# Two wide-and-narrow products in place of three, for the output units over 256 tokens

## What was changed

It concerns the O units over 256 tokens in five feed-forwards (two in each layer of the first block, and the last of the second block), all but the very last unit of each feed-forward (i = 3 of group 2), and the first three units of W_o in both layers.

- The high and low parts of an input become two halves of one tensor (`HH`, `FF`); the places in SBUF stay the same.
- In these units a block of high weights multiplies high and low input in one product of 512 columns. High x high lands in columns 0 to 255 of the bank, high x low in columns 256 to 511. The product of low weights with the high input, 256 columns, goes on top of the first half.
- DVE adds the first halves to the stream as before, drains, and adds the second halves (`low_pair`), and frees the banks only then.
- These units run in `halves`, tile by tile, also where there is a `ready` (i = 0 of a feed-forward's group, j = 0 of W_o).

```diff
+        HH = sb("HH", [P, 2, 2, C, T], F32R)
+        Hh, Hl = HH[:, 0], HH[:, 1]
...
+        FF = sb("FF", [P, 2, 2, C, T], F32R)
+        Fh, Fl = FF[:, 0], FF[:, 1]
...
+        def low_pair(u):
+            return ps[:, 2 * u.par:2 * u.par + 2, T:2 * T]
+        def summed_late(n, g, kind, i):
+            return n == T and kind == "O" and (g, i) != (2, 3)
...
+            def two_products(u, x, kc, t, kc_n=C):
+                w = slice(P * t, P * t + P)
+                nc.tensor.matmul(two(bank(u, t)), wh[:, u.par, kc, w], x(kc), start=(kc == 0), stop=False,
+                                 skip_group_check=True)
+                return nc.tensor.matmul(bank(u, t, T), wl[:, u.par, kc, w], x(kc)[:, 0], start=False, stop=(kc == kc_n - 1),
+                                        skip_group_check=True)
+            def halves(u, x, kc_n=C, ready=None):
+                for t in range(2):
+                    pe.wait_ge(lo_done, u.lo_done(t))
+                    if t == 0:
+                        pe.wait_ge(banks_free[u.par], u.banks_free())
+                    for kc in range(kc_n):
+                        if ready is not None and t == 0:
+                            ready(kc)
+                        mm = two_products(u, x, kc, t, kc_n)
+                    mm.then_inc(mm_done, 1)
+            def both_parts(buf, s=0):
+                return lambda kc: buf[:, :, s, kc, :]
...
-                            linear(u, part(Fh, n), part(Fl, n), n, held, ready if i == 0 else None)
+                            if summed_late(n, g, kind, i):
+                                halves(u, both_parts(FF), held, ready if i == 0 else None)
+                            else:
+                                linear(u, part(Fh, n), part(Fl, n), n, held, ready if i == 0 else None)
...
-                    linear(Unit(k + M_WO + j), part(Hh, T, 1), part(Hl, T, 1), T, ready=m_ready if j == 0 else None)
+                    if j < 3:
+                        halves(Unit(k + M_WO + j), both_parts(HH, 1), ready=m_ready if j == 0 else None)
+                    else:
+                        linear(Unit(k + M_WO + j), part(Hh, T, 1), part(Hl, T, 1), T)
...
-                            stt(x, pair(u), 0.25, x, ALU.mult, ALU.add).then_inc(banks_free[u.par], 1)
+                            ins = stt(x, pair(u), 0.25, x, ALU.mult, ALU.add)
+                            if summed_late(n, g, kind, i):
+                                dve.drain()
+                                ins = stt(x, low_pair(u), 0.25, x, ALU.mult, ALU.add)
+                            ins.then_inc(banks_free[u.par], 1)
```

More of the change, by code:

```diff
@@ L275, in build @@
         Xx, Xc = XX[:, 0], XX[:, 1]
[L276 to L279, removed]
+        hh_ctx_at = off[0] + 4 * C * T
+        hl_ctx_at = off[0] + 3 * 4 * C * T
+        HH = sb("HH", [P, 2, 2, C, T], F32R)
+        Hh, Hl = HH[:, 0], HH[:, 1]
         edges = sb("edges", [P, 7 * P], at=hl_ctx_at)
         fh_at = off[0]
-        Fh = sb("Fh", [P, 2, C, T], F32R)
-        fl_at = off[0]
-        Fl = sb("Fl", [P, 2, C, T], F32R)
+        fl_at = off[0] + 4 * 2 * C * T
+        FF = sb("FF", [P, 2, 2, C, T], F32R)
+        Fh, Fl = FF[:, 0], FF[:, 1]
         decay = sb("decay", [P, C, T], at=fh_at)
@@ L2155, in ffn @@
                                 add_modulation(*adding)
-                            add_gated(u, i, n, gate)
+                            add_gated(u, i, n, gate, summed_late(n, g, kind, i))
                         lo(u.later(2), 1)
@@ L2171, in add_tile, with add_gated @@
                 return ins
-            def add_gated(u, i, n, gate):
+            def add_gated(u, i, n, gate, in_halves=False):
                 dve.wait_ge(mm_done, u.mm_done(1))
@@ L2177, in add_gated @@
                     ins = add_tile(u, t, 2 * i + t, n, gate)
+                if in_halves:
+                    dve.drain()
+                    for t in range(2):
+                        x, kc = Xx[:, 2 * i + t, :], 2 * i + t
+                        ins = stt(x, low_pair(u)[:, t], gate(kc, 0), x, ALU.mult, ALU.add)
                 ins.then_inc(banks_free[u.par], 1)
```

## The computation

```python
def swiglu_ffn(h, w_in, w_out):
    g, u = jnp.split(h @ w_in, 2, axis=-1)
    return (jax.nn.silu(g) * u) @ w_out
...
x = x + 0.5 * swiglu_ffn(rms_norm(x, ffn1_norm[i]), ffn1_w_in[i], ffn1_w_out[i])
...
merged = jax.nn.sigmoid(ga + mb_a) * ya + jax.nn.sigmoid(gb + mb_b) * yb
x = x + merged @ w_o[i]
x = x + 0.5 * swiglu_ffn(rms_norm(x, ffn2_norm[i]), ffn2_w_in[i], ffn2_w_out[i])
```

## The kernel as it stood

| what | value |
|---|---|
| median of 3 runs | 3101.33 us (3100.0 to 3105.69) |
| span of the profiled execution | 3099.1 us |
| TensorE busy (matmuls) | 3049.1 us, 98% of the span |
| DVE busy | 2108.9 us, 68% |
| ACT busy | 1308.7 us, 42% |
| granted TensorE clock | 0.999 of full speed |

### Its profile

How to read it: one execution, slowest core, us unless ns; L and a number is a source line. 1 busy time by engine, 2 the same in 40 slices (tenths; PEclk the granted TensorE clock), 3 DMA queues, 4 the chain that set the end, 5 groups by cost and what they waited for, 6 DMA issues and landing times.

```text
span 3099.1 us, 51504 instructions
## 1 busy us (share of the span) xinstructions
PE 3049.1 (98%) x21499; PEld 2726.2 (88%) x21499; DVE 2108.9 (68%) x3542; ACT 1308.7 (42%) x1983; POOL 2.3 (0%) x6
## 2 busy tenths in 40 slices
PE   8999999999999999999999999999999999999999
PEld 8999999999999999997888866788887888886999
DVE  6768767667778766667666487766655676567655
ACT  4455555455455555454222232532224222246544
POOL 0000000000000000000000000000000000000000
PEclk9999999999999999999999999999999999999999
DMA  7655445657655455656444365545444444350763
GB/s 212 179 171 182 150 155 172 190 171 211 190 171 177 150 167 176 181 174 202 148 142 142 109 181 172 147 129 150 129 130 142 143 138 147 109 163 28 218 177 109
DMA packets 677985, 490.64 MB, mean 158 GB/s; under 512 B 23167, under 2 KB 671737, under 8 KB 677753
## 3 DMA queue, kind: packets, MB, share of 16 engines
q1 hardware_dynamic: 675449, 482.69, 52.0%
q10 hardware_dynamic: 2304, 4.66, 0.5%
HBM read 483.90 MB, written 3.39 MB: 157 GB/s over the span
## 4 chain that ended last, share of the span: by engine, by line
PE 89%; DVE 5%; ACT 2%; DMA 2%; DVEq 1%; issue 1%; SPq 0%; ACTq 0%
PE ps L718 28%; PE ps L720 27%; PE ps L719 27%; DVE wl L1952 1%; PE ps L1253 1%; ACT wh L1445 1%; DVE Pp L1944 1%; PE ps L864 1%; DMA raw<-in_ada_w 1%; DVE XX L1944 0%; PE ps L1060 0%; PE ps L802 0%; PE ps L847 0%; DMA shifted<-u_rows 0%; DVE Hl L1944 0%
## 5 line engine op out<-in xcount | busy, mean ns | idle before, releaser
L1952 DVE TENSOR_TENSOR wl<-raw,wh 128x1024 fp32r<-128x1024 f32 (+2 forms) x780 | 921.7, 1185 | 683.9 <-ACT wh L1445 682.6
L1445 ACT ACTIVATE wh<-raw 128x1024 fp32r<-128x1024 f32 (+2 forms) x780 | 795.4, 1026 | 1385.4 <-PE ps L720 1353.4
L718 PE MATMUL ps<-Fh,wh 128*128 128x256 f32 (+1 forms) x3296 | 1001.2, 304 | 6.4 <-DVE Fl L2671 1.6
L719 PE MATMUL ps<-Fl,wh 128*128 128x256 f32 (+1 forms) x3296 | 995.4, 302 | 0.0
L720 PE MATMUL ps<-Fh,wl 128*128 128x256 f32 (+1 forms) x3296 | 995.4, 302 | 0.0
L718 PE MATMUL ps<-Hh,wh 128*128 128x256 f32 (+1 forms) x2576 | 868.5, 337 | 5.0 <-DVE Hl L1944 2.6
L719 PE MATMUL ps<-Hl,wh 128*128 128x256 f32 (+1 forms) x2576 | 856.5, 332 | 0.0
L720 PE MATMUL ps<-Hh,wl 128*128 128x256 f32 (+1 forms) x2576 | 856.2, 332 | 0.0
L718 PEld LDWEIGHTS ps<-Fh,wh 128*128 128x128 f32 x3296 | 629.7, 191 | 35.1 <-issue 5.1
L720 PEld LDWEIGHTS ps<-Fh,wl 128*128 128x128 f32 x3296 | 629.8, 191 | 23.4
L719 PEld LDWEIGHTS ps<-Fl,wh 128*128 128x128 f32 x3296 | 629.9, 191 | 22.7
(11 more groups left out here) (325 smaller groups left out, 2037.8 us busy)
## 6 DMA issues: line engine op xcount, KB each, us to landing
raw<-in_ffn_w_in SPq DMA_DIRECT2D x176, 512.0 KB, 5.1
raw<-in_ffn_wi SPq DMA_DIRECT2D x176, 512.0 KB, 5.2
raw<-in_ada_w SPq DMA_DIRECT2D x144, 512.0 KB, 4.5
raw<-in_w_in SPq DMA_DIRECT2D x112, 512.0 KB, 4.5
raw<-in_ffn_w_out SPq DMA_DIRECT2D x64, 512.0 KB, 4.0
raw<-in_ffn_wo SPq DMA_DIRECT2D x64, 512.0 KB, 4.6
raw<-in_ffn_w_out SPq DMA_DIRECT2D x32, 384.0 KB, 3.4
raw<-in_ffn_wo SPq DMA_DIRECT2D x32, 384.0 KB, 3.8
```

The lines of the kernel that those rows point to most:

```text
L718: nc.tensor.matmul(o, wh[:, u.par, kc, w], xh(kc), start=(kc == 0), stop=False)
L719: nc.tensor.matmul(o, wh[:, u.par, kc, w], xl(kc), start=False, stop=False)
L1445: nc.scalar.activation(tile_of(wh[:, u.par], t, n), tile_of(raw[:, u.slot], t, n), ACT.Copy) \
L1952: V.tensor_tensor(tile_of(wl[:, u.par], t, n), tile_of(raw[:, u.slot], t, n), tile_of(wh[:, u.par], t, n).bitcast(F32), ALU.subtract).then ...
```

## Timing with the edit

New time over old: 1.0028, so close to no change.

The changed kernel takes 3110.69 us (median of 11 runs, 3108.75 to 3113.53) against 3101.66 for the one before: a ratio of 1.0028, 95% interval 1.002 to 1.0036, so 0.28% slower. The forecast was 3104.7 with a range of 3097 to 3111: the time lies inside, 6 us above the forecast and 0.3 us under the upper end. The likeliest case, no change within 0.2%, was missed by little; slower by over 0.2%, given 0.25, is what came. The profiled execution has a span of 3107.0, 7.9 more than before.

What follows compares the result with a forecast made beforehand. TensorE, busy 98% of the span, was taken as the bound. Steps -11.9, stalls +12.95 and slip +2.4 made +3.4 us on a span of 3099.1, carried over to 3104.7 us, range 3097 to 3111.

Steps and rivals of the forecast that it cites:

- The likeliest case: Whole kernel: no change within 0.2% (6.2 us), chance 0.65; a step of 0.347 and all stalls give 3104.7 us.
- slower by over 0.2%: Whole kernel: time rises by more than 0.2%, to 3114 us at a step of 0.357; chance 0.25.
- product steps, 916: In the changed feed-forward and W_o units, a step takes 0.347 us in place of 0.360, saving 11.9 us.
- stalls at first units: In first units of groups and W_o, TensorE waits for the last block's low part: 0.59, 0.81, 1.49 us each, 12.95 total.
- slip of the spread: Behind the first feed-forward in two layers, DVE's second adds delay the spread by 1.2 us each, 2.4 us total.
- the fixed part comes back in alternation: In alternating products, a long one behind a short takes 0.24: step 0.357, 3114 us, deciding from 0.350; chance 0.25.

Runs made afterwards that it cites:

- second profile: The changed kernel run once more with no edit, for another profile; measured 3109.61 us, ratio 1.0025 against the kernel before.

## Afterwards

### Why the prediction came out as it did

| term (us) | forecast | after, by its profile |
|---|---|---|
| product steps, 916 | -11.9 (13 ns) | -8.6 (9.4 ns; 11.4 in the second profile) |
| stalls at first units | +12.95 | +12.1 (10 x 0.54, 5 x 0.76, 2 x 1.44) |
| slip of the spread | +2.4 | +2.55, and 0.35 in the stage behind |
| start of the input, 512-token stages, convolution | 0 | -0.4, +0.4, and -2.9 in the convolution (1.7 of it the half clock of the kernel before) |
| load of `raw<-in_ada_w` | 0 | +4.5 (2.95 of waiting, 1.5 of half clock) |
| sum | +3.4 | +8.0; the spans differ by 7.9 |

The time lies inside the range in part by luck: the steps and the load cost 7.8 us more than forecast, and the 2.9 us of the convolution, which weren't forecast either, took some of it back.

- **The stalls** were right in place, number and size; 0.05 smaller each, because the steps ahead of them take 0.353. That the order makes them is shown in both directions. Not seen ahead: in group 2 the stall stands in front of a wait for DVE anyway, so that taking it away there gives most of it back.
- **The slip** was right in place, and nearly in size: only behind the first feed-forward of each layer. Without the second adds 3.7 us go, 0.4 more at each spread than the adds had cost there.
- **The product step is the term that was mis-sized.** 0.347 was taken as the sum of the plain streams; alternation runs at 0.3467 or at 0.353, which of them varies from one execution to the next, and the first profile's mean of 350.6 costs 3.3 us. The rival "the fixed part comes back in alternation" holds in part: half of it does, in some stretches, and at 350.6 the step is at the bound from which that rival was to decide. Sorted, the step is 0.349 each time.
- **A term was missing**: what the place of the code does, and what a long wait does to the clock. The 1504 instructions of TensorE that are gone ahead of the last feed-forward moved a fetch into the load that TensorE waits for, and behind the longer wait the clock was at half. The idle waits in the kernel before show that the place alone does it.

Open: what sets the length of the step behind a stall, and with it the form; why the load lands 2 to 3 us late when the fetch itself takes 0.9 to 2.2; and why the clock falls behind some waits and not behind others of like length.

### What to carry to other kernels

A merged product is worth its saving only if the order in which inputs become ready keeps its place: price the last block's due time first. Sorting the products, long ones first, gave the last block more time here, and a steady step between the two forms of the alternation. Removing a stall pays only where TensorE itself sets what comes next. And any edit that changes the number of instructions shifts the code fetches: a few idle waits at the start of the program tell such a shift (here 2.7 us in one kernel and 3.1 in the other) from the work itself. Where a wait of TensorE grows, read the granted clock behind it as well.

### What the runs showed of the hardware

- Alternating products of 512 and 256 columns settle in a repeating form: 346.7 ns a step in the mean (mostly 230 + 117 in each), or 353 in a period of three steps (241 + 120, 236 + 113, 233 + 117). Behind a plain stream of 256 columns all profiles show the second; behind a stall either.
- A fetch of 16384 bytes of TensorE's program takes 0.9 to 2.2 us on a DMA engine near this load; where one starts 1.9 to 3.4 us behind the issue of this load of two halves of 512 KB, the second half lands at 7.1 to 8.1 us in place of 5.0 to 5.1 where the fetch starts at 4.3 to 4.4.
- The granted clock was 0.50 behind all six waits of 3.6 to 4.6 us for that load, which cost 1.4 to 2.8 us more, and stayed at 1.00 behind the five of 1.5 to 2.3. At the convolution it fell behind 2.23 us of idle time in the kernel before, and not behind 2.40 with 32 idle waits.
